# Reordering parts of weights, row copies, logarithms, page loads and last turns in a hybrid decoder layer

**Profiler page.** How to read it: one execution, slowest core, us unless ns; L and a number is a source line. 1 busy time by engine, 2 the same in 40 slices (tenths; PEclk the granted TensorE clock), 3 DMA queues, 4 the chain that set the end, 5 groups by cost and what they waited for, 6 DMA issues and landing times.

```text
span 2944.8 us, 60819 instructions
## 1 busy us (share of the span) xinstructions
PE 2848.6 (97%) x24051; PEld 2710.2 (92%) x24051; DVE 1772.2 (60%) x2752; ACT 1209.5 (41%) x1474; POOL 290.9 (10%) x544
## 2 busy tenths in 40 slices
PE   5999999989999999799999999999999999999999
PEld 2689999878888899699999999999999999999999
DVE  3433433544444433788888888888888755555553
ACT  3155555544444421544444444444444422222222
POOL 0000000112222000021111111111111000000000
PEclk8999999999999999899999999999999999999999
DMA  9995555357677666643333333333333633333323
GB/s 306 336 272 162 164 165 162 117 190 228 213 222 234 184 176 175 176 120 115 112 97 116 111 98 114 106 104 108 107 111 102 209 109 106 104 107 106 104 85 104
DMA packets 608980, 444.51 MB, mean 151 GB/s; under 512 B 14569, under 2 KB 556127, under 8 KB 607469
## 3 DMA queue, kind: packets, MB, share of 16 engines
q1 hardware_dynamic: 583874, 357.68, 41.4%
q0 software_dynamic: 23904, 84.15, 8.9%
q10 hardware_dynamic: 1044, 0.43, 0.1%
HBM read 408.14 MB, written 34.06 MB: 150 GB/s over the span
## 4 chain that ended last, share of the span: by engine, by line
PE 88%; DVE 4%; ACT 3%; DMA 3%; issue 1%; SPq 0%; ACTq 0%; DVEq 0%; POOLq 0%
PE ps L781 43%; PE ps L1231 36%; PE ps L797 2%; DMA xr<-in_w_ada_dram 1%; DMA wide_act<-in_w_ada_dram 1%; PE ps L1024 1%; PE ps L1039 1%; PE ps L877 1%; PE ps L905 1%; PE ps L1028 1%; PE ps L939 1%; PE ps L1072 1%; ACT w_hi L1341 1%; PE ps L821 0%; DMA page<-in_cache_k_dram 0%
## 5 line engine op out<-in xcount | busy, mean ns | idle before, releaser
L1231 PE MATMUL ps<-ops,w_hi 128*128 128x288 f32 x4608 | 919.0, 295 | 1.5 <-DVE w_lo L2292 1.5
L1231 PEld LDWEIGHTS ps<-ops,w_hi 128*128 128x128 f32 x4608 | 740.2, 189 | 1.8 <-DVE w_lo L2292 1.8
L1231 PE MATMUL ps<-ops,w_lo 128*128 128x288 f32 x2304 | 678.1, 294 | 0.0
L1891 DVE TENSOR_TENSOR w_lo<-raw,w_hi 128x1024 fp32r<-128x1024 f32 x240 | 293.5, 1225 | 618.5 <-ACT w_hi L1341 617.5
L781 PE MATMUL ps<-gs,w_hi 128*128 128x288 f32 x3072 | 533.9, 296 | 0.0
L1341 ACT ACTIVATE w_hi<-raw 128x1024 fp32r<-128x1024 f32 x240 | 253.3, 1057 | 646.1 <-PE ps L781 627.4
L781 PEld LDWEIGHTS ps<-gs,w_hi 128*128 128x128 f32 x3072 | 452.2, 189 | 0.0
L1231 PEld LDWEIGHTS ps<-ops,w_lo 128*128 128x128 f32 x2304 | 436.3, 189 | 0.0
L781 PE MATMUL ps<-act_hi,w_hi 128*128 128x288 f32 x1792 | 402.4, 306 | 5.8 <-DVE act_lo L2264 2.7
L781 PE MATMUL ps<-act_lo,w_hi 128*128 128x288 f32 x1792 | 386.2, 297 | 0.0
L781 PE MATMUL ps<-act_hi,w_lo 128*128 128x288 f32 x1792 | 386.1, 297 | 0.0
(11 more groups left out here) (377 smaller groups left out, 3169.6 us busy)
## 6 DMA issues: line engine op xcount, KB each, us to landing
raw<-in_w_up_dram SPq DMA_DIRECT2D x120, 512.0 KB, 4.3
raw<-in_w_down_dram SPq DMA_DIRECT2D x128, 384.0 KB, 3.3
raw<-in_w_in_dram SPq DMA_DIRECT2D x80, 512.0 KB, 5.3
ada_q<-in_w_ada_dram SPq DMA_DIRECT2D x80, 512.0 KB, 5.5
page<-in_cache_k_dram POOLq DMA_DIRECT2D x64, 512.0 KB, 4.6
page<-in_cache_v_dram POOLq DMA_DIRECT2D x64, 512.0 KB, 4.5
ax<-in_w_up_dram SPq DMA_DIRECT2D x48, 512.0 KB, 5.1
wide_act<-in_w_ada_dram SPq DMA_DIRECT2D x22, 1024.0 KB, 14.3
```

The costliest lines, as they stand in the source:

```text
L1231: mm = pe.matmul(ps[:, bank, 0:HALF], w[slot][:, kk, :], moving(i, kk, low), start=i not in ADDED and kk == 0 and w is w_hi and not low, s ...
L1891: dve.tensor_tensor(w_lo[s][:], raw[s][:], w_hi[s][:].bitcast(F32), ALU.subtract).then_inc(lo_done, 1)
```

**Starting point.**

| what | value |
|---|---|
| time, median of 3 (lowest, highest) | 2942.36 us (2938.41, 2946.62) |
| profiled execution | 2946.96 us, span 2944.8 us, mean granted clock 0.988 |
| TensorE busy, weight loads | 2848.6 us (97%), 2710.2 us (92%) |
| VectorE, ScalarE, GpSimd busy | 1772.2 us (60%), 1209.5 us (41%), 290.9 us (10%) |
| chain that ended last | TensorE 88%, VectorE 4%, ScalarE 3%, DMA 3% |

**Computes.**

```python
mod = (silu(c) @ w_ada + b_ada)                       # six vectors of 2048 per request
hn = rmsnorm(x, g_norm1) * (1 + sc1) + sh1
q, k, v, xl, gl = split(hn @ w_in)                    # 8 heads of 128, RG-LRU of 1024
q, k = rmsnorm(q, g_q), rmsnorm(k, g_k)
attn = stick_breaking(q, k, v, b_sb)                  # prompt: causal. sample: itself + 8 pages of 128 per request
#   z = q.k*scale + bias; w = exp(log_sigmoid(z) + sum of log_sigmoid(-z) over later keys); o = w @ v
xc = causal_conv4(xl)
r, i = sigmoid(xc @ w_a + b_a), sigmoid(xc @ w_x + b_x)      # 8 blocks of 128
log_a = -8 * r * softplus(-lam); a = exp(log_a)
h[t] = a[t]*h[t-1] + sqrt(1 - a[t]^2) * i[t] * xc[t]
x = x + gt1 * (concat(attn, h * gelu(gl)) @ w_out)
u = causal_conv3((rmsnorm(x, g_norm2) * (1 + sc2) + sh2) @ w_up)   # 2 x 6144
x = x + gt2 * ((gelu(ug) * uv) @ w_down)
# also returned: k, v, the last rows before each convolution, the last h
```

**Change tried.** Nothing is computed otherwise; what changes is the order, and in one place the queue. Key pages 4 to 15 are loaded by SyncE, ahead of the weight blocks of recurrent turns 2 to 7, instead of by GpSimd. The small products `self_sums` are put into the middle of the last weight block of turn 0, and VectorE makes the arguments of the last head's weights ahead of the convolution taps. In the later turns VectorE's `lo` 4 and `lo` 5 and the taps change places with the recurrence and the page scans, and ScalarE's `hi` 6 comes one point earlier. In each head both logarithms now precede both exponentials; in the first head block 8's `hi` comes after the copies of the modulation rows. The third operand of the first up tile is prepared before the last output tile. In the last group three of five turns of output quarter 2 come ahead of the last product. The diff is cut to its core.

```diff
@@ -163,6 +163,14 @@
+def page_wait(n):
+
+    if 4 <= n < 16:
+        name = f"early_page{n % 4}"
+        return name, again(name, 16 * (n // 4))
+    return f"page_loaded{n % 4}", 16 * (n // 4 + 1 - (3 if n >= 16 else 0))
+
+
 def gate_bank(i, which):
...
@@ -623,6 +635,16 @@
                 lru_block(n)
+
+            sp.wait_ge(sem("pt_loaded"), 16)
+            for k in range(4, 16):
+                b, at = page_of(k)
+                number = sp.value_load(pt[0:1, 8 * b + at:8 * b + at + 1], min_val=0, max_val=npool - 1)
+                sp.wait_ge(sem("left_turned"), k - 3)
+                sp.wait_ge(sem("right_turned"), k - 3)
+                sp.dma_start(page[k % 4][:].rearrange("p h d -> p (h d)"),
+                             ck[bass.ds(number, 1)].rearrange("n p c -> p (n c)")) \
+                  .then_inc(sem(f"early_page{k % 4}"), 16)
...
@@ -1064,7 +1087,8 @@
                                           start=b % 2 == 0 and g == 0, stop=False, skip_group_check=True)
-                pe.wait_ge(sem(f"page_loaded{n % 4}"), 16 * (n // 4 + 1))
+                loaded_sem, count = page_wait(n)
+                pe.wait_ge(sem(loaded_sem), count)
                 for g in range(2):
@@ -1116,18 +1140,23 @@
             sums(NH)
-            pe.wait_ge(sem("self_sp_ready"), 1)
-            pe.wait_ge(sem("vn_taken"), NH)
-            for a in range(2):
-                for g in range(2):
-                    for j in range(4):
-                        mm = pe.matmul(ps[32 * j:32 * j + 32, 2, 2 * a + g:2 * a + g + 1], zs[:, 4 * g + j, 32 * a:32 * a + 32],
-                                       neg_ones[:, 0:1], start=True, stop=True)
-            mm.then_inc(sem("self_sums"), 1)
-            pe.wait_ge(sem("sample_taken"), NH)
-            pe.matmul(ps[0:SAMP, 4, :], neg_later[0:SAMP, 0:SAMP], zs[0:SAMP].rearrange("p h q -> p (h q)"),
-                      start=True, stop=True).then_inc(sem("self_mm"), 1)
-            lru_block(0, 3)
+
+            def self_sums(kk):
+
+                if kk != 4:
+                    return
+                pe.wait_ge(sem("self_sp_ready"), 1)
+                pe.wait_ge(sem("vn_taken"), NH)
+                for a in range(2):
+                    for g in range(2):
+                        for j in range(4):
+                            mm = pe.matmul(ps[32 * j:32 * j + 32, 2, 2 * a + g:2 * a + g + 1], zs[:, 4 * g + j, 32 * a:32 * a + 32],
+                                           neg_ones[:, 0:1], start=True, stop=True)
+                mm.then_inc(sem("self_sums"), 1)
+                pe.wait_ge(sem("sample_taken"), NH)
+                pe.matmul(ps[0:SAMP, 4, :], neg_later[0:SAMP, 0:SAMP], zs[0:SAMP].rearrange("p h q -> p (h q)"),
+                          start=True, stop=True).then_inc(sem("self_mm"), 1)
+            product(turn(B_LRU, 0, 4), 3, gps[0], act_hi, act_lo, first=False, last=True, k0=KB, between=self_sums)
             weigh(NH)
@@ -1275,6 +1304,8 @@
                     for c in range(4):
+                        if last and m == 3 and c == 3:
+                            turn_y(2, (0, 1, 2))
                         if first and isinstance(g, int) and g == 0:
@@ -1286,15 +1317,15 @@
                         four(m)
-                        turn_y(m - 1)
+                        turn_y(m - 1, (3, 4) if m == 3 else None)
                 else:
-            def turn_y(n):
+            def turn_y(n, some=None):
                 for e, (q, t) in enumerate(ENDS):
-                    if q != n and (q != "states" or n):
+                    if q != n and (q != "states" or n) or some and t not in some:
                         continue
@@ -1501,8 +1532,8 @@
                 act.activation(high[:, T:2 * T], sqk[:], ACT.Copy).then_inc(sem("high_ready"), 1)
-                for n in range(6, 9):
-                    hi(u, n)
+                hi(u, 6)
+                hi(u, 7)
                 act.wait_ge(sem("ada_used"), 8)
@@ -1512,6 +1543,7 @@
                 act.sem_inc(sem("rows_taken"), 1)
+                hi(u, 8)
                 hi(u, 9)
@@ -1520,11 +1552,12 @@
                     first_head()
-                for src, b0, mm, rd, done in ((sqq, 2, "ssq_mm", "rq_taken", "rq_ready"),
-                                              (sqk, 5 if prev else 4, "ssk_mm", "rk_taken", "rk_ready")):
+                both = ((sqq, 2, "ssq_mm", "rq_taken", "rq_ready"), (sqk, 5 if prev else 4, "ssk_mm", "rk_taken", "rk_ready"))
+                for src, b0, mm, rd, done in both:
                     act.wait_ge(sem(mm), i + 1)
                        .then_inc(sem(rd), 1)
+                for src, b0, mm, rd, done in both:
                     act.wait_ge(sem(rd), i + 1)
@@ -1668,10 +1701,10 @@
                         hi(u, 5)
+                    if p == 12:
+                        hi(u, 6)
                     if s is not None and p == (12 if s else 5):
                         page_weights(s)
-                    if p == 13:
-                        hi(u, 6)
             def mix(*ks):
@@ -1715,6 +1748,7 @@
                         up_hi(0, 0, 1)
+                        up_hi(0, 0, 2)
                     act.wait_ge(sem("x2_ready"), 4 * i + (j + 1))
@@ -1725,8 +1759,7 @@
             act.activation(rs2[:], rs2[:], ACT.Exp, scale=-0.5).then_inc(sem("rs2_ready"), 1)
-            for i in range(2, 4):
-                up_hi(0, 0, i)
+            up_hi(0, 0, 3)
             act.wait_ge(sem("ffn_state_turned"), 1)
@@ -2002,11 +2035,13 @@
-            def log_weights(i):
+            def log_args(i):
                 dve.wait_ge(sem("sums_mm"), i)
                 ins.then_inc(sem("arg_ready"), 1)
+
+            def masked(i):
                 dve.wait_ge(sem("w_exp"), i)
...
@@ -2198,20 +2234,21 @@
             dve.tensor_tensor(z3, wsl.rearrange("p (h q) -> p h q", q=SAMP), same3, ALU.mult).then_inc(sem("self_sp_ready"), 1)
+            log_args(NH)
             dve.memset(xlp[:, 0:3], 0.0)
             tap(0, 3)
-            tap(0, 2)
-            tap(0, 1)
-            tap(0, 0)
-            lo(u, 6)
-            log_weights(NH)
+            masked(NH)
             ch.step(dve.memset(wself[SAMP:P], 0.0))
             dve.tensor_tensor(spc, ps[0:SAMP, 4, :], spc, ALU.add).then_inc(sem("self_arg"), 1)
+            tap(0, 2)
+            tap(0, 1)
+            tap(0, 0)
+            lo(u, 6)
             dve.wait_ge(sem("self_exp"), 2)
@@ -2238,22 +2275,23 @@
                         recurrence_a(i)
-                    if p == 6:
-                        lo(u, 4)
                     if p == 7:
                         recurrence_b(i)
+                    if p == 8:
+                        lo(u, 4)
                     if p == 9:
-                        lo(u, 5)
                         pads(i)
                         tap(i, 2)
+                    if p == 10:
+                        tap(i, 1)
+                        tap(i, 0)
                     if s is not None and p == (10 if s else 2):
                     if p == 10:
-                        tap(i, 1)
-                        tap(i, 0)
+                        lo(u, 5)
                     if p == 13:
@@ -2268,9 +2306,8 @@
             take_right(NL, 0)
-            mix(*MIX[3:13])
+            mix(*MIX[3:15])
             recurrence_a(NL)
-            mix(*MIX[13:15])
             recurrence_b(NL)
@@ -2335,6 +2372,8 @@
                         up_lo(0, 0, 1)
+                        up_sum(0, 0, 2)
+                        up_lo(0, 0, 2)
                     dve.wait_ge(blk_used, u[0] + (k + 2))
@@ -2390,14 +2429,12 @@
                                       s2[:, :, 0:NB].unsqueeze(3).to_broadcast(k4), ALU.mult))
-            up_sum(0, 0, 2)
             dve.wait_ge(sem("rs2_ready"), 2)
             dve.wait_ge(sem("hs2_ready"), 1)
-            up_lo(0, 0, 2)
             take_mod(3, M_OUT + 9, 4, 19)
...
@@ -2670,7 +2705,7 @@
             for i, p in POINTS:
-                if (i, p) >= (0, 4) and (key_page(i, p) is not None or value_page(i, p) is not None):
+                if i and (key_page(i, p) is not None or value_page(i, p) is not None):
                     load(i, p)
```

More of the change, by code:

```diff
@@ L228 @@
 SECOND_LIFE = {
-    "w11_loaded0": ("wide_loaded0", 64), "w11_loaded1": ("wide_loaded1", 64), "g_saved": ("wide_loaded2", 64),
+    "early_page0": ("wide_loaded0", 64), "early_page1": ("wide_loaded1", 64), "early_page2": ("wide_loaded2", 64),
+    "early_page3": ("wide_loaded3", 64),
+    "w11_loaded0": ("wide_loaded0", 112), "w11_loaded1": ("wide_loaded1", 112), "g_saved": ("wide_loaded2", 112),
     "y_stored": ("wide_loaded6", 96), "y_odd": ("wide_loaded7", 96),
@@ L232 @@
     "far_loaded3": ("o_mm", 8), "far_loaded4": ("wide_loaded6", 64), "far_loaded5": ("wide_loaded7", 64),
-    "gin_loaded": ("wide_loaded3", 64), "sums_turned": ("vecs_turned", 1), "gate_tap": ("vecs_turned", 2), "x_summed": ("vecs_taken", 3), "value_tap": ("vecs_taken", 5), "u_made": ("x1_ready", 16), "x2_back": ("wide_loaded5", 64),
```

(7 more changed lines are left out.)

**Estimate beforehand.** TensorE is busy for 97% of the span, so only small scattered waits and slow stretches can be won back. The terms sum to 12.6 us, giving 2929.8; allowing for returning waits, the forecast is 2931 us, between 2922 and 2941.

**Effect.** Faster: a run takes 0.58% less time than it did.

The changed kernel takes 2927.25 us (median of 5, 2923.87 to 2929.55) against 2945.42 us for the kernel before (median of 5, 2938.41 to 2947.74). The ratio is 0.9942, 95% interval [0.9931, 0.9953]: about 17 us less.

What follows compares the result with a forecast made beforehand.

Steps and rivals of the forecast that it cites:

- The sample's small products moved into a weight block: Start of the recurrent stage: filling TensorE's wait for the sample's scores gains 2.7 us, plus at least 2.0 us of slow clock.
- The other orders in the recurrent turns, with the last turns: Recurrent turns and last turns: new orders bring perhaps 0.5 us, since TensorE waits little for them.
- Mixed rows ahead of the recurrence: Behind the mixed rows: copying the last attention rows ahead of the recurrence clears 1.5 of the 2.7 us wait.
- Both logarithms first: Last head: grouping the logarithms ahead of the exponentials shortens its chain and clears its 1.2 us wait.
- The first head's rows: First head: the copy of the rows comes one block's part earlier, gaining 1.0 of the 2.6 us.
- Pages by SyncE: Pages 4 to 15: SyncE's loading keeps turn 2's weights from competing, gaining 2.5 of 3.2 us waited for pages.
- Low part of the third operand off VectorE's chain: Between output and up projection: VectorE is the chain, and this low part leaving it gains 1.2 us.
- The way to the other side: Later turns: SyncE holds weights behind the last page, TensorE's clock falls, costing some 20 us; 2950 us. Slower: chance 0.05.

**Why the prediction was right, and where its steps missed.**

The forecast was 2931 us with a chance of 0.62 for faster; 2927.25 us was measured, ratio 0.9942 [0.9931, 0.9953]. The total held, but by luck. One term was far too small (0.5 us for what measured 6.6), and three that were to bring 4.7 us together brought little or nothing. The gain was also larger than forecast, 17 us and not 11: the forecast started from 2942.36 us, and the kernel before has 2945.42 in the comparison.

**The main cause** is that VectorE and ScalarE now do first what TensorE waits for next and put the splitting of later weights (VectorE's part of it is called the low part here) behind it, in the recurrent stage. With the new orders of turns 1 to 7 and of the mixed rows alone the kernel took 2936.54 us against 2944.34 (ratio 0.9973 [0.9958, 0.9987], 7.9 us). With the new order of turn 0 on both TensorE and VectorE alone it took 2939.37 us (0.9985 [0.9976, 0.9995], 4.4 us). Together that is 12.3 of the 17 us. The traces of one execution each say the same: with chance falls of the clock taken off, the lead, by which the same matmuls start sooner than in the kernel before, grows by 5.9 us in turn 0, 5.6 in turns 1 to 7 and 2.0 at the mixed rows, out of 16.8.

Point by point:

- *The sample's small products moved into a weight block: 2.7 us of wait and 2.0 us of clock.* The mechanism was right, and the clock's part was too small. The wait is gone, the granted clock behind it is 1.00 instead of 0.50 (1.2 GHz, half of the 2.4 GHz), and 5.8 us were gained up to the first page turn with this part alone, so that the clock's part was 3.1 us (three windows of 4 us in the kernel before, at a mean clock of 0.89, 0.50 and 0.76, give 3.4 us at most). I had counted only one window of 4 us at half speed, while the next one was also low (0.76 in 586 to 590 us). The prediction named TensorE's move only; that move alone brought nothing (2945.45 against 2944.34 us), because TensorE then waited 3.5 us for VectorE's masked weights and the clock fell there (0.51 and 0.50 in the two windows behind). VectorE's new order is what lets it pay.
- *The other orders in the recurrent turns, with the last turns: 0.5 us.* This is the step that failed. "TensorE waits little for them" was wrong: the list of waits had 3.6 us for VectorE's key copies, 2.0 and 1.0 us for ScalarE's turned weights, and the lead grew by 5.6 us in turns 1 to 7 (5.7 in the kernel that holds only these orders). The waits for key copies fell by 3.2 us. At the one read closely, the cause is a low part, not needed until the next turn, that waited 2.39 us for ScalarE while the recurrence and a key copy stood behind it. The waits for turned weights fell by 2.0 us, as VectorE's page scans no longer stand behind another such low part. The last turns brought 1.0 us.
- *Mixed rows ahead of the recurrence: 1.5 us.* Right: the wait fell from 2.7 to 1.0 us, and 2.0 us were gained.
- *Both logarithms first: 1.2 us.* Right: 1.3 us at the last head. For these functions ScalarE shows two table loads of 1283 ns per head instead of four. The Trainium skill (ScalarE: Activation LUTs, "What ACT_TABLE_LOAD costs") gives about 1283 ns for one, and the trace agrees. It adds a drain of about 1380 ns to each switch; here the load begins 0.02 us behind the last function and the next function 0.02 us behind the load, and the measurement decides.
- *The first head's rows: 1.0 us.* Missed, and twice over. The copy of the rows came earlier and the wait of 2.6 us went, with the low clock behind it (0.50 in 158 to 162 and 0.67 in 162 to 166 us before, 1.00 after): TensorE's lead grew from 0.9 us at 150 us to 5.7 us at 170 us. It was 0.2 us at 234 us. At the first head's scores TensorE waited 3.7 us for a step of 0.20 us on VectorE (`mod`), and the clock fell behind that wait (0.71 in 178 to 182 us). That step stood behind the low part of a weight block that ScalarE could start on at 174.2 us in both kernels, after waiting 4.8 us for it before and 8.6 us after. The DMA engines are fully busy there (a DMA share of 1.10 in 150 to 182 us of the changed kernel), and the prediction looked neither at them nor at VectorE's order. Whether the step ahead of that low part keeps the gain was not tried.
- *Pages by SyncE: 2.5 us.* Not seen. The wait for pages was 3.2 us before and 3.7 us after. With GpSimd's loads put back in the changed kernel the wait was 5.2 us and the kernel took 0.9957 [0.9940, 0.9974] of the time before, against 0.9942 [0.9931, 0.9953] with SyncE's loads: the intervals overlap, and what the move is worth is not settled. TensorE now asks for the pages up to 9 us earlier, so the same wait isn't the same state of the queues.
- *Low part of the third operand off VectorE's chain: 1.2 us.* Not seen. With it and the last turns alone the kernel took 2941.02 us against 2941.51 (1.0000 [0.9990, 1.0009]). SyncE issues 20 loads for the modulation there in 33.8 us before and 33.7 us after, and in the changed kernel the chain that ended last goes through them and then through VectorE's scaling. Whether they alone hold the pace was not tried.
- *The way to the other side, SyncE holding the later weights back and the time 2950 us.* It did not happen: no wait of TensorE for a weight block in the recurrent turns appears in the changed kernel.

The parts measured alone (turn 0, the later turns with the mixed rows, rows with logarithms, third operand with last turns) sum to 4.4 + 7.9 + 1.8 + 0 = 14.1 us, each give or take 3 to 4 us, so the 3 us that are left are within the noise.

**What to carry to other kernels.**

Read the order of each helper engine as a queue in front of the busy one: work that is not needed until much later, and that may itself wait (here a low part waiting for its high part), belongs behind the copy that frees TensorE, and such waits must be summed over their repetitions, since waits of about 1 us each, in six places, made up 5.2 us here. A wait that is filled pays only if the next thing needed is ready as well, so move both sides together. Ahead of a fixed arrival, such as a weight block from a loaded queue, an engine that gets there sooner only waits longer, and so does whatever stands behind it in its queue (here a step of 0.20 us that held TensorE for 3.7 us).

**What the runs showed of the hardware.**

- The clock's fall behind a short stop is not a fixed price. Behind a stop of 2.7 us, between 571 and 581 us, the lowest window of 4 us had a mean of 0.50 to 0.56 in each of the four profiled kernels that have it, mostly the lower level of 1.2 GHz; filling the stop gained 3.1 us beyond the stop itself. Behind another stop of 2.7 us, which all eight profiled kernels have between 624 and 634 us, it fell in seven (0.61 in 636 to 640 us in the kernel before) and stayed at 1.00 in one, which gained 1.8 us on that stretch with nothing changed there. Behind a stop of 1.2 us it fell to 0.67 in one profiled execution and stayed at 1.00 in four others with the same stop, and behind one of 1.7 us, between 986 and 1004 us, it fell in three of eight (0.57 in 1004 to 1008 us in the kernel before). These two falls cost 1.5 and 1.1 us, which is part of the scatter between executions. The Trainium skill (TensorE: Matmul & The Clock Gate, "What's actually happening") says that at its start one and the same kernel has more or fewer slow matmuls from run to run; these traces show such chance at later stops too.
- Two stretches scatter most. From the first instruction to the second head's scores at 233.7 us the profiled kernels with nothing changed there differ by up to 2.5 us, and from the sum of squares at 1197.8 us to the last output tiles by up to 3.7 us. Differences of 1 to 2 us are found by comparing a stretch of the trace, not by whole times.
